# A third mask table staged in a second place, ahead of the shifted V copies

**Trace summary.** The page is one execution under the profiler, slowest core; times in us unless marked ns, Lnnn a source line. Parts: engine busy times, 40 slices in busy tenths (PEclk is TensorE's granted clock), DMA queues, the critical chain, the costliest instruction groups (busy, mean ns, idle before and its releaser), DMA issues.

```text
span 614.1 us, 11720 instructions; the slowest of 8 cores (604.0 to 614.1 us)
## 1 busy us (share of the span) xinstructions
PE 500.1 (81%) x3488; PEld 241.2 (39%) x3488; DVE 434.7 (71%) x773; ACT 401.5 (65%) x654; POOL 147.1 (24%) x143
## 2 busy tenths in 40 slices
PE   0799957998999878899999986757789989978890
PEld 0344523543544433444544443223334334333330
DVE  1244546886888755578788885567569999999674
ACT  2254337574777747677887777767678888865551
POOL 5020300010000010002211122111013456457576
PEclk9999997998999979999999999687889999999996
DMA  8999981185324580000000006300030232221324
GB/s 132 159 194 168 202 165 62 60 159 134 88 86 105 123 145 0 2 1 2 2 2 2 2 2 141 65 1 1 20 119 1 105 102 70 105 102 71 136 106 169
DMA packets 16381, 50.80 MB, mean 83 GB/s; under 512 B 1824, under 2 KB 7392, under 8 KB 14784
## 3 DMA queue, kind: packets, MB, share of 16 engines
q0 software_dynamic: 7824, 19.14, 19.9%
q1 hardware_dynamic: 8496, 30.91, 15.5%
HBM read 56.86 MB, written 8.39 MB: 106 GB/s over the span
## 4 chain that ended last, share of the span: by engine, by line
PE 39%; DVE 17%; issue 16%; ACT 12%; DMA 10%; POOL 2%; SPq 2%; DVEq 1%; ACTq 0%; POOLq 0%
PE pr L248 17%; PE ps L248 13%; DMA stg<-tab 5%; DMA xt<-xG 3%; DVE yr L1022 3%; ACT px L612 2%; DVE mv L1075 2%; DVE y L950 2%; PE pv L327 2%; SPq L232 1%; DVE p L870 1%; DVE ke L975 1%; PE pv L491 1%; PE pr L427 1%; ACT sig L657 1%
## 5 line engine op out<-in xcount | busy, mean ns | idle before, releaser
L248 PE MATMUL ps<-xt,w 128*128 128x512 bf16 x576 | 145.5, 408 | 0.6 <-ACT x L651 0.6
L248 PE MATMUL pr<-xt,w 128*128 128x512 bf16 x384 | 93.3, 388 | 0.0
L248 PEld LDWEIGHTS ps<-xt,w 128*128 128x128 bf16 x576 | 57.9, 104 | 69.9 <-issue 17.3
L1212 POOL TENSOR_TENSOR s<-yr,cm 128x384 bf16<-128x384 f32 x32 | 26.4, 826 | 200.2 <-DVE yr L1022 200.2
L612 ACT ACTIVATE px<-ps 128x928 f32<-128x928 f32 (+1 forms) x48 | 46.0, 959 | 11.6 <-PE ps L302 11.5
L248 PE MATMUL pr<-w,xs 128*128 128x512 bf16 x160 | 38.2, 396 | 18.6 <-DMA w<-w_in 16.9
L248 PEld LDWEIGHTS pr<-xt,w 128*128 128x128 bf16 x384 | 34.8, 99 | 41.9 <-issue 5.8
L248 PE MATMUL pr<-w,xt 128*128 128x512 bf16 x192 | 45.3, 381 | 0.1
L427 PE MATMUL pr<-at,vh 128*128 128x128 bf16 x128 | 18.7, 226 | 30.1 <-POOL s L1212 29.9
L327 PE MATMUL pv<-p,vx 128*64 128x176 bf16 (+5 forms) x640 | 30.8, 236 | 10.2 <-DVE p L870 7.5
L581 ACT ACTIVATE xs<-xt 128x1024 bf16<-128x1024 bf16 x20 | 19.5, 1044 | 28.2 <-DMA xt<-xG 25.0
(11 more groups left out here) (138 smaller groups left out, 1006.3 us busy)
## 6 DMA issues: line engine op xcount, KB each, us to landing
stg<-tab SPq DMA_DIRECT2D x12, 896.0 KB, 5.4
lnb<-xN SPq DMA_DIRECT2D x16, 512.0 KB, 4.0
out<-lnb SPq DMA_DIRECT2D x15, 512.0 KB, 2.6
w<-w_in POOLq DMA_DIRECT2D x5, 1024.0 KB, 10.7
xt<-xG POOLq DMA_DIRECT2D x4, 1024.0 KB, 30.6
w<-w_in POOLq DMA_DIRECT2D x3, 768.0 KB, 57.7
xt<-xE POOLq DMA_DIRECT2D x4, 512.0 KB, 11.8
w<-w_out POOLq DMA_DIRECT2D x2, 1024.0 KB, 13.1
```

Source lines behind the costliest of these rows:

```text
L248: ins = e.matmul(out, lhsT=lhs(k), rhs=rhs(k), start=(k == 0), stop=(k == 7))
L1212: e.tensor_tensor(out=S16[n % 2][:, m1 * 128:m1 * 128 + 384].rearrange("p (m c) -> p m c", m=3), in0=YR[:, :, :], in1=CM[n % 2][:, m1:m1 + ...
```

**Starting point.**

| quantity | value |
|---|---|
| median of three runs | 614.17 us |
| profiled execution, its own time | 615.64 us |
| its span, slowest core (5) | 614.1 us |
| spans of all cores | 604.0 to 614.1 us |
| PE, DVE, ACT, POOL busy | 81%, 71%, 65%, 24% |
| chain that ended last: PE, DVE, issue, ACT, DMA | 39%, 17%, 16%, 12%, 10% |
| the same chain, "DMA stg<-tab" | 5% |
| table load (896 KB), median from issue to landing | 5.4 us |

**Reference program.**

```python
def neighbourhood_attention(q, k, v, rpb):
    ...
    s = jnp.einsum('brqhd,brakhd->bhrqak', q_blk, k_blk) * scale
    bias = rpb[:, dr[:, None, :, None], dc[None, :, None, :]]
    s = jnp.where(in_win[None, None, None, :, None, :], s + bias[None], -jnp.inf)
    p = jax.nn.softmax(s.reshape(B, H, rows, Q_BLOCK_W, kr * K_BLOCK_W), axis=-1)
    outs.append(jnp.einsum('bhrqak,brakhd->brqhd', p, v_blk))
    ...
def hybrid_layer(x, ...):
    h = jnp.einsum('btd,de->bte', x, w_in) + b_in
    o_a = neighbourhood_attention(q_a, k_a, v_a, rpb) * silu(g_a)
    o_h = ...            # two gated linear scans, RMS norm, gate
    y = jnp.concatenate([o_a, o_h], -1) @ w_out + b_out
    return layer_norm(ALPHA * x + y)
```

**Patch.** Table 2 gets a place of its own, ST2, with its first half in the free 256 columns of x's group 0 (columns 0 to 127 of 7 of the 8 blocks) and its second half in those of group 5. SyncE's queue loads it right behind table 1, without a wait, ahead of the shifted copies of V; each half is split into 7 pieces of 128 float32 per partition. ScalarE reads table 2 from there. STG then takes table 3 at the place in the queue where it took table 2. The load of x into these places waits also for table 2 to have been read.

```diff
+    ST2 = [A("st2a", [128, 8, 256], F32, at=x_at)[:, 0:7, 0:128],
+           A("st2b", [128, 8, 256], F32, at=x_at + 5 * 8192)[:, 0:7, 128:256]]
...
             def table(t, hh):
+                if t == 2:
+                    e.wait_ge(S["tab2"], 32)
+                    e.activation(out=T16[0][:, hh, :].rearrange("p (a c) -> p a c", a=7), in_=ST2[hh], func=AF.Exp).then_inc(S["tabx"], 1)
+                    return
                 if hh == 0:
-                    e.wait_ge(S["tab"], 16 * (t + 1))
+                    e.wait_ge(S["tab"], 16 * (t + 1 if t < 2 else t))
...
                 if u == 5:
                     e.wait_ge(S["pv"], 15)
+                    e.wait_ge(S["tabx"], 6)
                     loadx(0, 0, 256, "xg0l")
...
             e.dma_start(out=STG[:, :], in_=d_tab[1]).then_inc(S["tab"], 16)
+            for hh in range(2):
+                e.dma_start(out=ST2[hh], in_=d_tab[2][:, hh * TW:(hh + 1) * TW].rearrange("p (a c) -> p a c", a=7)).then_inc(S["tab2"], 16)
 
             vshift(e, 1, "vx1")
...
             for u in range(16):
                 t = tab_of(u)
-                if (u == 0 or tab_of(u - 1) != t) and t + 2 < 12:
-                    e.wait_ge(S["tabx"], 2 * (t + 2))
+                if u > 0 and tab_of(u - 1) != t and t + 2 < 12:
+                    e.wait_ge(S["tabx"], 2 * (t + 2) if t > 1 else 4)
                     e.dma_start(out=STG[:, :], in_=d_tab[t + 2]).then_inc(S["tab"], 16)
```

More of the change, by code:

```diff
@@ L132, in build_nc @@
     XT = A("xt", [128, 6, 8, 512], BF16)
+    ST2 = [A("st2a", [128, 8, 256], F32, at=x_at)[:, 0:7, 0:128], A("st2b", [128, 8, 256], F32, at=x_at + 5 * 8192)[:, 0:7, 128:256]]
     ra = pos[0]
@@ L190, in build_nc @@
     names = ("cst bva bvh bout lnp wv wk wq wg wkr wqr wgr wi wqh wzf wzb wgh wo0 wo1 xg0h xg0l xg5l xg5h xg1 xg2 xg3 xg4 "
-             "tab vx1 vx2 xn0 xn1 xn2 xn3 so0 so1 so2 so3 "
+             "tab tab2 vx1 vx2 xn0 xn1 xn2 xn3 so0 so1 so2 so3 "
              "ini ipool der lbe lbs lb1 lb2 "
```

**Predicted.** DMA was taken to bound the kernel at table 2, a prize of 9 to 11 us; about 10 us for extra packets put table 3 at 101 us or slightly above, leaving 2.5 us gained: 611.7 us, between 605 and 616.5 us.

**After the run.** Change in run time: -1.4%.

The changed kernel takes 605.09 us in the median (604.84 to 607.93, 4 runs), beside 614.13 us for the kernel before on the same chip: a ratio of 0.9864 with a 95% interval of 0.983 to 0.9898. That is 9.0 us less, where 2.5 us were forecast.

A forecast was written before the change was run, and what follows sets the result against it.

The forecast's parts named there:

- The bound and the prize: At table 2: DMA bounds; ScalarE's 9.35 us stall and slower matmuls behind it are worth 9 to 11 us, 1.8% at most.
- How much of the prize is had: Tables 2 and 3: table 2's stall shrinks by 3 to 6 us; table 3's wait decides, 4 us gained to 3 us lost.
- The term of about 10 us for the added packets: Table 2's 1,792 packets, ahead of copies and table 3: about 10 us, table 3 at 101 us or slightly above.
- The price of a 512-byte packet: Table 2's load: half of 126 ns by bytes, 7 us of all 16 engines; like a whole copy packet, 14 us.
- The rate beside the other queue: SyncE's queue beside the other until about 82 us: 55 or so packets a us, so table 2 lands at 86 to 90.
- The copies behind them: Shifted copies behind table 2: end at 93 to 100 us, before or about when unit 2 needs them, costing little themselves.
- Free time behind the copies: Transfer engines: no free time from 64 to 78 us, and SyncE's queue still working off the copies from 78 to 86 us.
- That packets cost by their bytes or by their number: Table 2's 1,792 packets of 512 bytes: 7 us of all 16 engines if by bytes, 14 us if like whole copy packets.
- The late table 3 that the prediction expected: Table 3's load behind the added packets: lands at 99.5 to 106.5 us, where it was read without waiting at 103.30 us.
- The rest of the way: Behind table 3 all goes as before, and the shift carries to the end of the kernel.

**Why the prediction was right or wrong.**

**The bound and the prize: right.** The prediction said that transfers bound the kernel here: ScalarE and, behind it, TensorE stand for table 2, the third mask table, whose load is queued behind the shifted copies of V, and the stall and the slower matmuls behind it are worth 9 to 11 us on the slowest core. The changed kernel took 605.09 us instead of 614.13 us, 9.0 us less. The main cause of the outcome is that this stall is gone: on the slowest core of before ScalarE stood 9.35 us for table 2, on the others 4.2 to 7.7 us; after the change no core stands for it, and from the read of table 1 to the read of table 3 the eight cores need 17.3 us instead of 26.0 us in the mean, 6.7 of these 8.7 us being the stall itself. On that slowest core, core 5, the stretch went from 28.8 to 17.5 us; 9.35 of the 11.3 us are the stall, and nearly all of the 2 us left come from the stretch behind it, in which the granted clock was 0.51 for 7.9 us and eight matmuls took 3.54 us instead of 1.90. With the same load in its own place but behind the copies, the stall came back with 4.3 to 6.9 us and the kernel took 612.62 us beside 614.93 us.

**How much of the prize is had: wrong, and this is the step that failed.** The prediction held that the added 1,792 packets push the transfers back: table 2 at 86 to 90 us, with 3 to 6 us of its stall left of nine, and table 3 at 99.5 to 106.5 us, near or behind where it was read before, so that only 2.5 us stay. Table 2 was complete at 81.1 to 82.7 us and table 3 at 89.3 to 93.0 us on the eight cores, in the mean 0.7 us later than the load that had stood at that place in the queue before (87.4 to 92.5 us). The term of about 10 us for the added packets is thus 0.7 us. It is luck that the measured 605.09 us still lies inside the stated range, whose lower end is 605 us: the prediction's own terms went from 4 us gained to 3 us lost, that is from 610 to 617 us. Nor does its sum close: 92.5 + 10 puts table 3 at 102.5 us and leaves 0.8 us, not 2.5. These terms were mis-sized:

- The price of a 512-byte packet. It was bounded by 63 and 126 ns, from the mean packet of a mixed stretch (605 packets of 1,024 bytes at 108 ns, 38 of 7,168 bytes at 611 ns and others). The packets took 48 ns, so 1,792 of them are 1792 x 48 / 16 = 5.4 us of all engines, not 7 to 14.
- The rate beside the other queue. 55 packets a us were taken. On the core of the profile the queue moved 1,072 packets from 64 to 78 us, 77 a us, with 27.1% of the engine time, where the slowest core of before had 606 packets and 24.9%; in the mean of the cores it moved 102 packets a us. The other queue was not slowed by it: its copies landed at 79.3 to 80.7 us instead of 80.6 to 84.6 us.
- The copies behind them. They were taken to cost what they cost before. By the packet records 584 of their packets of 1,024 bytes took 82 ns each and 696 took 98 ns before; after the change 1,245 took 66 ns and 35 took 88 ns, so (584 x 82 + 696 x 98 - 1245 x 66 - 35 x 88) / 16 = 1.9 us of engine time came back. After the change they run when the other queue is nearly done (21 packets of it from 78 to 86 us in the mean of the cores, where there were 118 before). That this is the reason is argued from these counts, not shown by a run of its own: with table 2 in 256-byte pieces the copies ran as late and took 88 ns.
- Free time behind the copies. The prediction read the engines as full up to 86 us and counted none behind that. In the last 5 us before table 2 landed they were busy for only 42% in the mean of the cores, and after the change for 65% in the last 5 us before table 3 landed, so a part of the added packets cost nothing. How the 5.4 us divide among these terms is not shown.

**That packets cost by their bytes or by their number: both bounds missed the limit that bites.** With table 2 in twice as many pieces, 3,584 of 256 bytes, the kernel took 612.43 us, and yet the engines had table 2 ready in time. The wait moved to table 3 (3.6 to 5.3 us) and to the copies (0.8 to 2.3 us), because SyncE was held up for 14 and 8 us in handing over transfers, then needed 12 us for the copies and issued table 3 at 90.3 to 92.8 us instead of 84.0 to 86.4 us. Once issued, table 3 landed in 4.5 to 5.9 us, no slower than after the change (4.8 to 7.0 us). The late table 3 that the prediction expected is real, but it takes twice as many packets, and it comes from the late issue.

With whole rows of 3,584 bytes the engine time was less (256 x 206 / 16 = 3.3 us), but table 3 came later, at 91.1 to 95.2 us, and five cores waited 1.0 to 3.0 us for it (609.4 us, ratio 0.9905 to the kernel before). The counts point to the other queue: GpSimd's queue moved 789 packets from 64 to 78 us in the mean of the cores beside 1,005, and its copies ran on into those of SyncE's, to 83.7 to 85.8 us. That this delayed table 3 is argued, not shown by a run of its own.

The Trainium skill, "DMA: Bandwidth & Descriptors", section "Queues, rings and completion order", has each engine go round robin between the queues for which it has work, a whole packet at a time, and means by a packet a group of typically 9 to 17 descriptors. The turns agree with the counts from 64 to 70 us, where both queues have work: 114 and 114 with whole rows, 223 and 218 with 512-byte pieces on the slowest cores. A packet of the trace is a single transfer, and such a count is 7 to 14 of them an engine and queue, so turns of one or a few fit it better than groups of that size; no run here settles it. Later the counts part, from 72 to 78 us by up to 2.4 to 1 with 512-byte pieces and 6.9 to 1 with 256-byte ones. The same page of the Trainium skill, section "Specifications", gives 512 bytes as the least transfer for the full rate; in these traces, beside a second busy queue, 512-byte packets ran at 10.8 bytes a ns and 3,584-byte ones at 17.4, so by this measure 512 bytes had not yet the full rate.

**Both halves of the change are needed.** With the own place alone, 612.62 us beside 614.93 us, the stall stayed. With the order alone (the old staging place, table 2 loaded ahead of the copies as soon as table 1 had been read) the kernel took 613.27 us beside 614.93 us, a ratio of 0.9989 whose interval (0.9969 to 1.0008) includes no change: the stall of table 2 was at most 1.9 us, but ScalarE stood 1.9 to 5.1 us for table 3 and TensorE up to 2.0 us for the copies, since SyncE could hand over neither until table 1 was read at 78 us, and the 16 copies took it 13 us. The own place lets table 2 be issued at 55 us and all copies but the first from 70 to 72 us on, 8 us earlier than with the order alone, and that leaves them enough time.

**The rest of the way: nearly right.** The shift carries to the end, as predicted, but for 1.2 us: the mean span fell by 7.5 us, the stretch of tables 1 to 3 by 8.7 us. The slowest core gained more than the mean, 10.8 us between the two profiled spans: the core with the longest stall was the slowest and the two with the shortest stalls were the fastest, and the spread of the spans fell from 10.1 to 3.6 us. The prediction's sum was made for the slowest core only and did not look at this evening out. Of the 1.2 us, 0.2 lie ahead of table 1, 0.2 between table 3 and the last table and 0.8 behind it. There TensorE's granted clock stood at the 1.2 GHz level for 53.6 us in the mean, beside 52.5 us before; half of that difference, an estimate, is 0.5 us, and the rest is open. The same holds more strongly where a wait came back: from table 3 to the last table the clock stood at that level for 3.8 us with the order alone, 4.1 us with 256-byte pieces and 2.6 us with whole rows, beside 0.4 us before, and this stretch was 1.5, 1.3 and 1.0 us longer. So a wait here costs its own length and, where TensorE stood and its clock then fell, something behind it.

**What to carry to other kernels.**

When a load is late because of what stands ahead of it in its queue, the remedy is an earlier place in the queue and a destination that is free by then; here the place alone gave 2.3 us, the order alone 1.7 us, which the noise does not tell from nothing, and both gave 9.0 us. Read the price of a packet from packets of its own size, and look at each transfer that stands behind the one that is moved: the three variants that moved table 2 ahead and lost part of the gain lost it at the next load, not at the one that was moved. The cut of a load into pieces works in two directions: with small packets the other queue moved more in the same time, and with too many the engine that issues them was held up. The gain also leaves little room: on the tightest core ScalarE already waits 0.1 us for table 3.

**What the runs showed of the hardware that was not expected.**

The issue of a transfer is held up while many packets already handed over are waiting: an issue that takes 0.8 us elsewhere took 15.2 us behind 1,792 packets of 512 bytes (changed kernel, core 7; 14.0 to 15.6 us on the eight cores), and ended when 340 to 503 of the 1,792 had started. With packets of 256 bytes the issue of the second half of table 2 took 14.2 to 16.3 us behind the 1,792 packets of the first, and the first copy then 7.6 to 8.8 us. With 256 packets of 3,584 bytes the longest issue took 3.8 to 6.5 us. The timeline of the changed kernel, core 7:

```profile
56.03 1.04 SPq L1259 DMA_DIRECT2D st2b<-tab  x1
...
57.16 15.18 SPq L233 DMA_DIRECT2D vx<-vx  x1
...
74.38 0.79 SPq L233 DMA_DIRECT2D vx<-vx  x1
```

Fewer and larger packets for the same bytes did not help: with table 2 in whole rows its load landed about 5 us sooner, but the next table 2.0 us later in the mean, and the ratio to the kernel before was 0.9905 (0.9872 to 0.9937), where the changed kernel with 512-byte packets has 0.9864 (0.983 to 0.9898). The intervals overlap.
